# All low-half subtractions of a two-layer MoE decoder on VectorE, none on GpSimd

### Which function is being tuned?

```python
def grouped_moe(x, router_w, router_bias, w_gate, w_up, w_down):
    logits = jnp.einsum('td,de->te', xt, router_w)
    scores = jax.nn.sigmoid(logits)
    ...
    for e in range(N_EXPERTS):
        h = jax.nn.silu(xt @ w_gate[e]) * (xt @ w_up[e])
        y = y + gates[:, e:e + 1] * (h @ w_down[e])

for i in range(DEPTH):
    m = short_conv_mixer(...) if i % 2 == 0 else chunked_sgu_mixer(...)
    x = layer_norm(DEEPNORM_ALPHA * x + m, ln_mix_g[i], ln_mix_b[i])
    f = grouped_moe(x, router_w, router_bias, moe_w_gate[i], moe_w_up[i], moe_w_down[i])
    x = layer_norm(DEEPNORM_ALPHA * x + f, ln_ffn_g[i], ln_ffn_b[i])
```

### What does the change do?

All 464 subtractions are VectorE's. In each layer it does units 0 to 7 of expert 0 after the routing, where it did 5 to 7; in the expert loop it does all 12 units of an expert in order. GpSimd is left with the copies of index columns, the gathers and the scatters; its loop over the experts is written out. The second semaphore of the low halves is gone, and SyncE waits for one count.

```diff
--- before.py
+++ after.py
@@ -104,22 +104,7 @@
 BEFORE, RAW_BEFORE = last_users(slot_of), last_users(raw_slot)
 
 
-def pool_owned():
-
-    own = [False] * UNITS
-    for layer in (0, 1):
-        for k in range(5):
-            own[gu0(layer, 0) + k] = True
-        for e in range(1, E):
-            own[gu0(layer, e) + 3] = True
-        for e in range(E):
-            own[dn0(layer, e) + 3] = True
-    return own
-
-
-POOL = pool_owned()
-LO_DVE = [sum(not x for x in POOL[:n + 1]) for n in range(UNITS)]
-LO_POOL = [sum(POOL[:n + 1]) for n in range(UNITS)]
+LO = [n + 1 for n in range(UNITS)]
 INDEX = list(range(UNITS))
 
 
@@ -331,7 +316,6 @@
         raw_in = [sem(f"raw_in{s}") for s in range((RING + MORE) // 2)]
         hi_ready = sem("hi_ready")
         lo_ready = sem("lo_ready")
-        lo_ready_p = sem("lo_ready_p")
         unit_used = sem("unit_used")
         xt_in = [sem(f"xt_in{c}") for c in range(4)]
         x_in = sem("x_in")
@@ -413,20 +397,9 @@
         block = ctx.enter_context(nc.Block())
 
 
-        def lo_sem(n):
-            return lo_ready_p if POOL[n] else lo_ready
-
         def wait_lo(eng, n, step=0, i=0):
 
-            eng.wait_ge(lo_sem(n), at(LO_POOL if POOL[n] else LO_DVE, n, step, i))
-
-        def lo_count(eng, n, step, i, reg):
-
-            value = at(LO_POOL if POOL[n] else LO_DVE, n, step, i)
-            if isinstance(value, int):
-                return value
-            eng.reg_mov(reg, value)
-            return reg
+            eng.wait_ge(lo_ready, at(LO, n, step, i))
 
         def raw_units(n, count=1):
 
@@ -447,13 +420,12 @@
                 act.wait_ge(unit_used, at(INDEX, BEFORE[n], step, i) + 1)
             nc.scalar.activation(hi[:, s, :], flat(raw_units(n)), ACT.Copy).then_inc(hi_ready, 1)
 
-        def split_lo(eng, n, step=0, i=0, count=None):
+        def split_lo(eng, n, step=0, i=0):
 
 
             s = slot_of(n)
-            eng.wait_ge(hi_ready, at(INDEX, n, step, i) + 1 if count is None else count)
-            eng.tensor_tensor(lo[:, s, :], flat(raw_units(n)), hi[:, s, :], ALU.subtract) \
-               .then_inc(lo_ready_p if POOL[n] else lo_ready, 1)
+            eng.wait_ge(hi_ready, at(INDEX, n, step, i) + 1)
+            eng.tensor_tensor(lo[:, s, :], flat(raw_units(n)), hi[:, s, :], ALU.subtract).then_inc(lo_ready, 1)
 
         def passes(out_, a_hi, a_lo, b_hi, b_lo, first, last):
 
@@ -577,7 +549,7 @@
                 with pool.If(load > T * turn):
                     pool.wait_ge(xgT_ready, E * (layer + 1))
                     pool.wait_ge(o.idx, turn)
-                    pool.wait_ge(lo_ready, LO_DVE[MOE[layer] + E * EU - 1])
+                    pool.wait_ge(lo_ready, LO[MOE[layer] + E * EU - 1])
                     expert(turn, 0)
                     with pool.Fori(0, E - 1) as i:
                         chain.enter(i, 1)
@@ -685,8 +657,6 @@
 
         @block.sync
         def _(sp):
-            counts = [sp.alloc_register("count0"), sp.alloc_register("count1")]
-
             def pair_of(w, c, i, k=2):
 
                 j = plus(c, i, k)
@@ -697,14 +667,7 @@
                 if raw_slot(n) >= RING and n - MOE[layer_of(n)] < len(RAW_ORDER):
                     sp.wait_ge(unit_used, MOE[layer_of(n)])
                 if RAW_BEFORE[n] is not None:
-                    m = RAW_BEFORE[n]
-                    if POOL[m] != POOL[m + 1]:
-                        first = lo_count(sp, m, step, i, counts[0])
-                        second = lo_count(sp, m + 1, step, i, counts[1])
-                        sp.wait_ge(lo_sem(m), first)
-                        sp.wait_ge(lo_sem(m + 1), second)
-                    else:
-                        wait_lo(sp, m + 1, step, i)
+                    wait_lo(sp, RAW_BEFORE[n] + 1, step, i)
                 sp.dma_start(flat(raw_units(n, 2)), src).then_inc(raw_in[raw_slot(n) // 2], 16)
 
             for c in range(4):
@@ -799,7 +762,7 @@
             nc.gpsimd.affine_select(out=bsb[:, :, :], in_=ws_sum[:, :, :], compare_op=ALU.is_ge, fill=0.0,
                                     base=0, pattern=[[0, H], [-1, P]], channel_multiplier=1).then_inc(ws_masked, 1)
 
-            def fetch(layer, c, i=0, later=None):
+            def fetch(layer, c, i=0):
 
 
                 e, b, n = plus(c, i), c % 2, plus(c + E * layer, i)
@@ -808,12 +771,10 @@
                     pool.wait_ge(xg_in[b], plus(16 * ((c + E * layer) // 2), i, 16))
                 src = idx[:, e:e + 1] if isinstance(e, int) else idx[:, bass.ds(e, 1)]
                 chain.step(nc.gpsimd.tensor_copy(idx_col[:, b:b + 1], src))
-                if later is not None:
-                    pool.reg_mov(spare, later)
                 pool.wait_ge(xrow_out[0], 16 * (layer + 1))
                 gather(pool, b, b).then_inc(xg_in[b], 16)
 
-            def add_out(layer, c, i=0, later=None):
+            def add_out(layer, c, i=0):
 
                 e, n = plus(c, i), plus(c + E * layer, i)
                 pool.wait_ge(y_copied, n + 1)
@@ -821,15 +782,10 @@
                     pool.wait_ge(y_out, n * 16)
                 src = idx[:, e:e + 1] if isinstance(e, int) else idx[:, bass.ds(e, 1)]
                 chain.step(nc.gpsimd.tensor_copy(out_col[:, :], src))
-                if later is not None:
-                    pool.reg_mov(spare, later)
                 pool.wait_ge(acc_out, 16 * (NT + 1) * (layer + 1))
                 scatter(pool, layer, y[0:T, c % 2, :], out_col[0:T, :]).then_inc(y_out, 16)
 
             def experts(layer):
-                for k in range(GU):
-                    if POOL[gu0(layer, 0) + k]:
-                        split_lo(pool, gu0(layer, 0) + k)
                 for t in range(NT):
                     pool.wait_ge(xrow_out[t], 16 * (layer + 1))
                 pool.wait_ge(idx_ready, layer + 1)
@@ -838,31 +794,13 @@
 
                 def turn(e, i=0):
 
-                    g, d = gu0(layer, e + 1) + 3, dn0(layer, e) + 3
-                    if isinstance(i, int):
-                        if e == 0:
-                            split_lo(pool, g)
-                        if e + 3 < E:
-                            fetch(layer, e + 3)
-                        if e:
-                            split_lo(pool, g)
-                            add_out(layer, e - 1)
-                        split_lo(pool, d)
-                    else:
-                        fetch(layer, e + 3, i, later=at(INDEX, g, 2 * EU, i) + 1)
-                        split_lo(pool, g, 2 * EU, i, count=spare)
-                        add_out(layer, e - 1, i, later=at(INDEX, d, 2 * EU, i) + 1)
-                        split_lo(pool, d, 2 * EU, i, count=spare)
-
-                turn(0)
-                with pool.Fori(0, 6) as i:
-                    chain.enter(i, 4)
-                    turn(1, i)
-                    turn(2, i)
-                chain.leave(6)
-                turn(13)
-                turn(14)
-                split_lo(pool, dn0(layer, E - 1) + 3)
+                    if e + 3 < E:
+                        fetch(layer, e + 3, i)
+                    if e:
+                        add_out(layer, e - 1, i)
+
+                for e in range(E - 1):
+                    turn(e)
                 add_out(layer, E - 2)
                 add_out(layer, E - 1)
 
@@ -1161,8 +1099,7 @@
             chain = Chain(dve, dve_step)
 
             def own_lo(n, step=0, i=0):
-                if not POOL[n]:
-                    split_lo(dve, n, step, i)
+                split_lo(dve, n, step, i)
 
             for c in range(4):
                 dve.wait_ge(xt_hi, c + 1)
@@ -1321,9 +1258,8 @@
                     route(layer, t - 1)
                 route(layer, NT - 1)
                 route_ids(layer)
-                own_lo(gu0(layer, 0) + 5)
-                own_lo(gu0(layer, 0) + 6)
-                own_lo(gu0(layer, 0) + 7)
+                for k in range(GU):
+                    own_lo(gu0(layer, 0) + k)
 
             def experts(layer):
                 m0 = E * layer
```

### Where does the old version spend its time?

One profiled execution on the slowest core, in us unless ns is written; L12 is line 12 of the kernel. 1 busy time (PEld: TensorE's weight loads), 2 busy tenths in 40 slices (PEclk: granted clock), 3 DMA queues, 4 the chain that ended last, 5 costly groups with the idle time before them and its releaser, 6 DMA issues.

```text
span 1240.2 us, 15761 instructions
## 1 busy us (share of the span) xinstructions
PE 1088.3 (88%) x5408; PEld 865.0 (70%) x5408; DVE 834.8 (67%) x905; ACT 662.7 (53%) x768; POOL 333.9 (27%) x228
## 2 busy tenths in 40 slices
PE   6999996399999999937999998999279999999970
PEld 5888885277777777727988887887157777777750
DVE  4445448579998887846221428846758988888946
ACT  4223215278877787842321315323458877777851
POOL 1000004235555444420000000000524554545432
PEclk9999998599999999977999999999689999999995
DMA  8234315479999999956321220252668999999954
GB/s 324 69 122 184 130 73 221 161 278 366 380 381 370 377 374 377 376 154 252 103 102 68 101 103 34 69 220 96 219 238 323 364 384 374 380 378 363 376 159 145
DMA packets 50348, 296.64 MB, mean 239 GB/s; under 512 B 7664, under 2 KB 7792, under 8 KB 20592
## 3 DMA queue, kind: packets, MB, share of 16 engines
q1 hardware_dynamic: 35664, 251.67, 52.5%
q0 software_dynamic: 8336, 23.60, 8.6%
q10 hardware_dynamic: 6288, 20.55, 4.4%
HBM read 273.78 MB, written 28.31 MB: 244 GB/s over the span
## 4 chain that ended last, share of the span: by engine, by line
PE 64%; DMA 15%; DVE 8%; issue 5%; POOL 4%; ACT 3%; POOLq 0%; SPq 0%; ACTq 0%; DVEq 0%
PE ps L460 20%; PE ps L462 19%; PE ps L461 19%; DMA raw_more<-in_w_moe 6%; DMA raw<-in_w_moe 4%; POOL lo L455 2%; DMA acc<-y,out_col 2%; ACT hi L448 2%; DVE lo L455 1%; DMA xg<-x_rows,idx_col 1%; PE ps L1639 1%; DVE X L1221 1%; PE ps L1576 1%; PE ps L1760 1%; DVE X L1229 1%
## 5 line engine op out<-in xcount | busy, mean ns | idle before, releaser
L455 DVE TENSOR_TENSOR lo<-raw,hi 128x1024 fp32r<-128x1024 f32 x296 | 399.1, 1388 | 142.2 <-ACT hi L448 139.8
L448 ACT ACTIVATE hi<-raw 128x1024 fp32r<-128x1024 f32 x336 | 341.7, 1054 | 100.8 <-PE ps L462 56.8
L455 POOL TENSOR_TENSOR lo<-raw,hi 128x1024 fp32r<-128x1024 f32 x40 | 109.1, 2731 | 549.7 <-ACT hi L448 549.7
L460 PE MATMUL ps<-hi,xgT_hi 128*112 128x512 f32 x512 | 205.7, 402 | 10.0 <-DVE xgT_lo L1333 10.0
L462 PE MATMUL ps<-hi,xgT_lo 128*112 128x512 f32 x512 | 202.5, 396 | 0.0
L461 PE MATMUL ps<-lo,xgT_hi 128*112 128x512 f32 x512 | 201.7, 394 | 0.0
L455 DVE TENSOR_TENSOR lo<-raw_more,hi 128x1024 fp32r<-128x1024 f32 x96 | 136.9, 1463 | 40.7 <-ACT hi L448 39.7
L448 ACT ACTIVATE hi<-raw_more 128x1024 fp32r<-128x1024 f32 x128 | 132.8, 1057 | 56.1 <-DMA raw_more<-in_w_moe 36.5
L460 PE MATMUL ps<-xT_hi,hi 128*128 128x512 f32 (+1 forms) x368 | 135.6, 368 | 12.8 <-DVE lo L455 10.8
L461 PE MATMUL ps<-xT_lo,hi 128*128 128x512 f32 (+1 forms) x368 | 134.6, 366 | 0.0
L462 PE MATMUL ps<-xT_hi,lo 128*128 128x512 f32 (+1 forms) x368 | 134.4, 365 | 0.0
(11 more groups left out here) (159 smaller groups left out, 1509.0 us busy)
## 6 DMA issues: line engine op xcount, KB each, us to landing
raw<-in_w_moe SPq DMA_DIRECT2D x128, 1024.0 KB
raw_more<-in_w_moe SPq DMA_DIRECT2D x64, 1024.0 KB
raw<-in_w_dense SPq DMA_DIRECT2D x40, 1024.0 KB
acc<-X ACTq DMA_DIRECT2D x10, 512.0 KB, 3.1
x_rows<-X ACTq DMA_DIRECT2D x8, 512.0 KB, 2.9
X<-acc SPq DMA_DIRECT2D x8, 512.0 KB, 6.1
xT_raw<-in_x_t SPq DMA_DIRECT2D x4, 512.0 KB, 8.6
X<-in_x SPq DMA_DIRECT2D x1, 2048.0 KB, 9.4
```

Of the source, the lines that this page charges most:

```text
L448: nc.scalar.activation(hi[:, s, :], flat(raw_units(n)), ACT.Copy).then_inc(hi_ready, 1)
L455: eng.tensor_tensor(lo[:, s, :], flat(raw_units(n)), hi[:, s, :], ALU.subtract) \
L460: nc.tensor.matmul(out_, a_hi, b_hi, start=first, stop=False)
```

### How long did it take before?

| what | value |
|---|---|
| median time; span of the profiled execution | 1244.56 us; 1240.2 us |
| busy: TensorE, VectorE, ScalarE, GpSimd | 1088.3, 834.8, 662.7, 333.9 us |
| subtractions on VectorE | 296 of 1388 ns (`raw`), 96 of 1463 ns (`raw_more`) |
| subtractions on GpSimd | 40 of 2731 ns (`raw`), 32 of 2454 ns (`raw_more`) |
| shortest subtraction on VectorE from 205 to 285 us | 1.207 us |
| layer 0, GpSimd subtracts units 0 to 4 of expert 0 | 199.01 to 210.25 us (four), 215.56 to 219.09 us (one) |
| layer 1, the same | 865.97 to 877.21 us (four), 880.39 to 884.47 us (one) |
| routing comparison `beats` (L1260) at 192.24 us, at 208.24 us | 0.22 us, 2.10 us |
| second comparison (L1261) at 874.92 us | 2.38 us |
| expert stages, about | 240 to 545 us, 906 to 1203 us |
| last GpSimd subtraction of a down unit ahead of the last dense load, layer 0 | 521.41 us, 2.87 us long; the load is issued by 524.68 us |
| TensorE waits for `hT_lo` at the end of layer 0 | 6.5 us |

### What did the forecast say?

VectorE's chain of waits was taken to bound the routing, DMA to pace the expert stages with TensorE busy 78.8 of 80 us. Gains of 5.6 + 4.3 + 2 + 1.5 = 13.4 us gave 1231 us, range 1222 to 1241.

### What happened to the run time?

Change in run time: -1.2%.

The kernel after the change takes 1230.53 us (median of four runs) against 1244.54 us before; the ratio is 0.988, with a 95% interval of 0.9853 to 0.9907. One of the four executions was in a slow state (1615.41 us at a granted clock of 0.658) and is left out of the ratio; the others took 1228.33, 1229.70 and 1231.37 us. The profiled execution spans 1226.6 us, 13.6 us less than before.

What follows compares the result with a forecast made beforehand.

Steps and rivals of the forecast that it cites:

- The routing term: Routing of both layers: VectorE's steps, no longer held up by GpSimd's subtractions, get back 5.6 us in layer 0, 4.3 in layer 1.
- The moved subtractions: Behind the routing: five more subtractions, 6 us of VectorE, fit TensorE's 11.3 us gather wait, ending some 3.5 us early.
- The step that failed: First gather behind the routing: TensorE's wait put at 11.3 us; weights fetched late there at no cost, no gain counted.
- The end of layer 0: End of layer 0: VectorE done about 2 us sooner, last dense load issued sooner, TensorE's 6.5 us wait shrinking by that.
- the earlier slot releases: Raw weight slots released earlier may give 1 to 2 us more; 1.5 us in the sum.
- VectorE would come out even: Expert loop: two more subtractions per expert, 2.4 us, against two held-up stretches of about 2.2 us each lost; nothing counted.
- The rival forecast: Late weight loads, 5.6 us a layer, not caught up and VectorE holding slots longer: about 1254 us; slower by over 1%: 0.06.

### Why was the prediction right, and in which terms it was not?

**What caused the gain.** The change took the kernel from 1244.54 to 1230.53 us, because GpSimd no longer subtracts during the routing, where its subtractions held up VectorE's steps on the chain of waits: 9.5 us of the gain lie there, 3.9 us at the gather behind it. Moving those ten subtractions alone took the kernel from 1245.16 to 1232.95 us (0.9907); moving the 62 others alone gave 1243.35 us (0.9991, interval 0.9976 to 1.0007). It is the time at which they ran, not their number: with all 72 left on GpSimd, but the first five of each layer behind the first two gathers, the kernel took 1235.99 us (0.9933), although the five then held up a step of the gates for 6.55 us and the expert stages grew by 5.6 and 6.6 us.

**The routing term was right.** The prediction's mechanism was that GpSimd's subtractions hold up VectorE during the routing. It took the excess of three VectorE steps over their undisturbed durations (in layer 0 3.25 and 3.06 us against 1.28 us, 2.10 us against 0.22 us; in layer 1 one norm step, one comparison and part of another) and got 5.6 us for layer 0 and 4.3 us for layer 1. The index columns came 5.41 and 4.13 us sooner. A comparison of 128x64 elements that takes 2.1 us computes nothing for most of it: it waits for the GpSimd subtraction under way, and ends with it (219.17 us, the subtraction 219.09 us). The weight loads that moved out of the routing too are not the reason. After the change a norm step took 1.28 us while the DMA engines stood at 1.03 (201 to 204 us) and GpSimd was idle. In the last norm a like step took 3.22 us with the DMA engines at 0.01 and a GpSimd addition of 2.34 us under way.

The Trainium skill, "SBUF — State Buffer", section "SBUF: two separate sides", has VectorE and GpSimd share a port pair that one of them takes for the whole instruction, VectorE when it reads two SBUF inputs or runs in a two-port mode. The trace agrees: the held steps of the routing are those with two SBUF inputs, while a pair of `bn_stats` with one input, started inside a GpSimd subtraction, kept its 1.29 us.

**The moved subtractions were free, as forecast.** Eight in a row took 9.16 us in the shadow of a 9.5 us gather wait; the prediction gave VectorE 3.5 us to spare before it is wanted again, 2.5 and 2.2 us were there.

**The step that failed: the gather was taken as fixed.** The prediction spoke of a wait of 11.3 us for the first gather and said of the weight loads, now issued later, only that they cost nothing. In fact they had been a burden: before, SyncE issued a 1 MB load at 226.99 us, 0.9 us ahead of the gather at 227.89 us. Now the slots come free only behind the routing, the first load is issued at 222.25 us, 0.2 us behind the gather at 222.05 us, and the wait is 9.47 and 9.18 us. That is 3.9 us for both layers that no term of the sum held. Holding that load, and the one behind it, until the gather had landed cut the waits of the kernel before to 14.0 us for both layers, from 22.6 us, and gave 1237.85 us in the one run made. Holding the loads back after the change cut them from 18.6 to 14.2 us and gave 1225.09 us. The Trainium skill, "DMA: Bandwidth & Descriptors", section "Queues, rings and completion order", says that a DMA engine takes turns between the queues that have work for it; shared engines fit these waits, but no run here shows the order of the packets.

**The end of layer 0 and the earlier slot releases were put too high.** The prediction had two smaller terms: 2 us from a last dense load issued sooner at the end of layer 0, and 1.5 us from raw slots that come free sooner in the expert loop. TensorE's 6.5 us wait for `hT_lo`, the low half of an expert's hidden rows, at the end of layer 0 shrank to 5.5 us, by 1.0 us. The expert stages gained 3.0 us in layer 0 and lost 0.8 us in layer 1, part of that loss at a granted clock of 0.79; the share of the 62 subtractions of the loop, 1.1 us of 1245.16 us, cannot be told from zero. The DMA engines stand at 1.02 in the middle of these stages both before and after, and move no more bytes per second with slots that come free sooner (368 and 375 GB/s, where it was 376). That VectorE would come out even was right: 834.8 us busy before, 833.3 us after, with 72 more subtractions.

**Why the total still fitted.** The missed 3.9 us of the gathers and the 3.5 us that were forecast for the tail and the slots are of like size, and nothing ties them to each other: that they cancel is luck. 1231 us were forecast and 1230.53 us measured, but only the routing term, 9.9 us forecast and 9.5 us measured, earned it.

**The rival forecast did not come about.** The prediction's way to a slower kernel, 1254 us, was that weight loads started late are not caught up. Two pairs do start late, at 222.25 us or after where they were issued at 203.70 and 210.28 us, but layer 0's expert stage was 3.0 us shorter all the same. With all four pairs held until 226.24 us the kernel took 1225.09 us.

### What carries over to other kernels?

When two engines share work, look at what each one's instructions do to the other's chain at that time: a tiny instruction that takes as long as a large one on another engine, and ends with it, is likely to be waiting for it. Put such work where the other engine waits anyway, and look at what follows there too: behind the gathers, GpSimd's subtractions held up the gates instead. In this kernel three GpSimd additions in the last norm still do it: three of VectorE's norm steps take 3.22 to 3.26 us there, on the chain, where 1.28 us is the undisturbed time. Moving them was not tried. And a bulk load issued just ahead of a small transfer that the chain waits for cost some 4 us each time here; try holding it until the small one has landed.

### What did the runs show of the hardware?

The hold works both ways. In the kernel before, VectorE's `hot` step (two SBUF inputs, 2.29 us) started at 214.58 us and kept its duration, and the GpSimd subtraction that came into it took 3.53 us, where five in a row took 11.68 us, 2.34 us each, in the run that put them behind the gathers. The timelines of VectorE and GpSimd, kernel before:

```profile
199.96 1.29 DVE L1213 BATCH_NORM_STATS2 stats<-X 128x6 f32<-128x512 f32 x2
...
214.58 2.29 DVE L488 TENSOR_TENSOR hot<-iota_s,posm 128x2048 bf16<-128x2048 bf16 x1
...
199.01 11.24 POOL L455 TENSOR_TENSOR lo<-raw,hi 128x1024 fp32r<-128x1024 f32 x4 [174.46 <-ACT hi L448]
215.56 3.53 POOL L455 TENSOR_TENSOR lo<-raw,hi 128x1024 fp32r<-128x1024 f32 x1 [5.31 <-ACT hi L448]
```

In the run with the five subtractions behind the gathers a product of 128x64 elements on VectorE, 0.21 us in the kernel before, took 6.55 us: it was not let in between GpSimd's subtractions, which followed each other without a gap, and ended with the last. And a cast with a single input, `tok_par<-gates`, 0.28 us otherwise, took 2.49 us at 237.55 us beside a GpSimd subtraction of 2.41 us that started at 237.49 us. So two SBUF inputs are not the only case that is held; whether this cast ran in a two-port mode no trace here shows.

After the change even the copy of one index column on GpSimd takes 1.22 us at 223.31 us, beside VectorE's row of subtractions; the same copy without them took 0.19 us at 229.14 us in the kernel before.

TensorE's wait for the first gather, from the same point of the program, was 11.0 to 11.9 us with a 1 MB load issued 0.8 to 0.9 us ahead of it, 9.1 to 9.5 us with the first load 0.2 us behind it, and 6.9 to 7.3 us with no weight load issued until the rows had landed.

With the five subtractions put behind the gathers, the index columns came 23.0 us after the `hot` step of layer 0's second tile, 1 us sooner than the 24.1 us after the change. TensorE's granted clock was 0.72 from 203.4 to 209.4 us in that run and 0.50, the lower of its two levels, from 203.9 to 210.5 us in the other, and eight turns of the rows took 1.09 us and 1.97 us. Why the clock differed isn't known.
